# Attention by pairs of key heads, with the sums of the exponents from a product with ones

### Which function is being tuned?

```python
scores = einsum('bnqgrd,bnkgd->bngrqk', q, kb) * HEAD_DIM ** -0.5
scores = where(valid, scores - slopes * dist, NEG_BIG)
m = maximum(max(scores, -1), sink_l)
p = exp(scores - m)
probs = p / (sum(p, -1) + exp(sink_l - m))
out = einsum('bngrqk,bnkgd->bqgrd', probs, vb)
return out.reshape(B, S, 1024) @ w_o
```

### What does the change do?

The groups are taken in pairs: both key heads that share 128 partitions, for one query tile. A pair's scores alternate between the lower and the upper 64 partitions, and pairs 0 and 1 now stand inside the last four query products, two query heads at a time. The probabilities are not divided any more. Their sums come from a product of the turned exponents with a block of ones (the sink's column is turned along as one more key of the third chunk), which puts every sum into 64 partitions of a second PSUM bank; values and ones alternate between the two halves of the output partitions. VectorE then takes the reciprocal of the sums of a pair, multiplies, and splits the heads into high and low parts, which ScalarE and VectorE did before. The filler products ahead of the softmax are gone, the scores' buffer holds six groups instead of three, and the banks of the output projection are shifted by one.

```diff
-            def normalise(gi):
-                dve.wait_ge(exp_ready, GROUP * (gi + 1))
-                dve.wait_ge(dve_step, step(dve.reciprocal(srec[:, gi % 3, :], ssum[:, gi % 3, :])))
-                for r in range(GROUP):
-                    part = probs[:, gi % 3, r, 0:KEYS]
-                    ins = dve.tensor_scalar(part, part, srec[:, gi % 3, r:r + 1], None, ALU.mult)
...
-            def scores(gi):
-                i, rr, s = GROUPS[gi]
-                rows = slice(s * HD, (s + 1) * HD)
+            def scores(q, r):
+                i, rr, _ = GROUPS[2 * q]
                 pe.wait_ge(kv_kept, 4)
-                for r in range(GROUP):
-                    e = GROUP * gi + r
-                    pe.wait_ge(q_kept, GROUP * rr + r + 1)
+                pe.wait_ge(q_kept, GROUP * rr + r + 1)
+                for s in range(2):
+                    rows, e = slice(s * HD, (s + 1) * HD), 2 * (GROUP * q + r) + s
                     if e >= 3:
                         pe.wait_ge(score_kept, e - 2)
                     pe.matmul(bank[e % 3][0:QT, 0:KEYS], qT[rows, GROUP * rr + r, QT * i:QT * (i + 1)],
                               kT[rows, rr, 1 + QT * i:1 + QT * i + KEYS], start=True, stop=True
                               ).then_inc(score_done, 1)
...
+            def weigh_values(q, j):
...
+                if j == 0 and q >= 1:
+                    pe.wait_ge(heads_scaled, q)
+                pe.wait_ge(probs_T_kept, 6 * q + 2 * j + 2)
+                for s in range(2):
+                    other = 1 - s
+                    pe.matmul(bank[TURN_OUT[0]][s * HD:(s + 1) * HD, 0:GROUP * QT],
+                              V[0:m, 3 * i + j, (2 * rr + s) * HD:(2 * rr + s + 1) * HD], probs_T[0:m, s, j, :],
+                              start=j == 0, stop=j == 2).then_inc(av_done, 1)
+                    pe.matmul(bank[TURN_OUT[1]][other * HD:(other + 1) * HD, 0:GROUP * QT],
+                              one_cols[0:keys, :], probs_T[0:keys, other, j, :],
+                              start=j == 0, stop=j == 2).then_inc(av_done, 1)
...
             for c in range(KT):
-                tile(G_Q + c, [(B_Q + c, 0, KT)], NQ, x_at(Q0, NQ))
+                def rows_between(k):
+                    if k in (2, 5):
+                        scores((c - HALF_KT) // 2, 2 * (c % 2) + k // 3)
+
+                tile(G_Q + c, [(B_Q + c, 0, KT)], NQ, x_at(Q0, NQ), between=rows_between if c >= HALF_KT else None)
...
-            stay_warm(WARM_IN_SOFTMAX, TURN_IN[0])
-            for gi in range(NG):
-                turn_probs(gi)
-                if gi + 2 < NG:
-                    scores(gi + 2)
-                weigh_values(gi)
...
+            for q in range(PAIRS):
+                for part in range(GROUP):
+                    if part < 3:
+                        turn_probs(q, part)
+                    if q + 2 < PAIRS:
+                        scores(q + 2, part)
+                    if part >= 1:
+                        weigh_values(q, part - 1)
...
-                    act.activation(row, row, ACT.Exp, scale=-1.0, bias=nmax[:, gi % 3, r:r + 1],
-                                   accum_out=ssum[:, gi % 3, r:r + 1]).then_inc(exp_ready, 1)
+                    act.activation(row, row, ACT.Exp, scale=-1.0, bias=nmax[:, gi % AHEAD, r:r + 1]).then_inc(exp_ready, 1)
...
+            def heads_split(q):
...
+                dve.wait_ge(av_done, 12 * (q + 1))
+                dve.wait_ge(dve_step, step(dve.reciprocal(inverse[:, :], bank[TURN_OUT[1]][:, 0:GROUP * QT])))
+                dve.tensor_tensor(heads[:, :], bank[TURN_OUT[0]][:, 0:GROUP * QT], inverse[:, :], ALU.mult).then_inc(heads_scaled, 1)
...
+                dve.tensor_copy(XH[where], parts).then_inc(att_hi, 1)
...
+                dve.tensor_tensor(XL[where], parts, XH[where].bitcast(F32), ALU.subtract).then_inc(att_lo, 1)
```

More of the change, by code:

```diff
@@ L94 @@
 WARM_AT_START, WARM_IN_CONV, WARM_IN_NORM, WARM_IN_TURNS = 14, 9, (18, 18, 18, 11, 11), 2
-WARM_IN_SOFTMAX = 6
+AHEAD = 6
 PIECE = 1024
@@ L174, in build_program @@
             V = sb("v_rows", [KCH, 6, NKV * HD], where=a)
-            probs = sb("probs", [QT, 3, GROUP, KEYS + 1], where=a)
+            probs = sb("probs", [QT, AHEAD, GROUP, KEYS + 1], where=a)
+            one_cols = sb("ones_by_keys", [KCH, HD], where=a)
+            inverse = sb("one_over_sums", [P, GROUP * QT], where=a)
+            heads = sb("heads", [P, GROUP * QT], where=a)
             probs_T = sb("probs_t", [KCH, 2, 3, GROUP * QT], where=a)
@@ L204, in build_program @@
         sink_neg = sb("minus_sink", [P, NH])
-        nmax = sb("minus_max", [QT, 3, GROUP])
-        ssum = sb("exp_sum", [QT, 3, GROUP])
-        srec = sb("one_over_sum", [QT, 3, GROUP])
+        nmax = sb("minus_max", [QT, AHEAD, GROUP])
         bank = [ctx.enter_context(nc.psum_tensor(f"bank{i}", [P, 512], F32)) for i in range(8)]
@@ L282, in build_program @@
         exp_ready = sem("exp_ready")
-        probs_ready = sem("probs_ready")
+        key_ones_set = sem("ones_by_keys_set")
+        heads_scaled = sem("heads_scaled")
         probs_turned = sem("probs_turned")
         probs_T_kept = sem("probs_t_kept")
-        av_done = sem("av_done")
+        av_done = sem("values_and_sums_done")
         att_hi = sem("attention_hi_ready")
@@ L297, in build_program @@
         POOL_LOWS = (2, 4, 6)
+        HALF_KT = KT // 2
         TURN_IN, TURN_OUT, TURN_PROBS = (4, 5), (6, 7), (4, 5, 3)
@@ L325, in build_program, with turned @@
         ffn_tiles(1)
-        tile_bank = [(3, 6, 7)[(g - G_Q) % 3] if G_Q <= g < G_O else g % 4 for g in range(len(tiles))]
-        GROUPS = [(i, rr, s) for i in range(2) for rr in range(2) for s in range(2)]
+        tile_bank = [g % 4 if g < G_Q else (3, 6, 7)[(g - G_Q) % 3] if g < G_O else (g - G_O + 1) % 4
+                     for g in range(len(tiles))]
+        GROUPS = [(i, rr, s) for rr in range(2) for i in range(2) for s in range(2)]
         NG = len(GROUPS)
+        PAIRS = NG // 2
+        def turned(gi):
+            return 6 * (gi // 2) + 5 + gi % 2
         def piece_lo(p):
@@ L460, in _, with set_sink @@
             split_x(2)
-            lows(B_K + LEAD, B_O + LEAD)
-            pool.wait_ge(sink_negated, 1)
[L463 to L468, removed]
+            def set_sink(gi):
+                _, rr, s = GROUPS[gi]
+                if gi >= AHEAD:
+                    pool.wait_ge(probs_turned, turned(gi - AHEAD))
+                h = head_of(rr, s, 0)
+                pool.tensor_copy(probs[:, gi % AHEAD, :, KEYS], sink_neg[0:QT, h:h + GROUP]).then_inc(sink_set, 1)
+            lows(B_K + LEAD, B_Q)
+            pool.memset(one_cols[:, :], 1.0).then_inc(key_ones_set, 1)
+            pool.wait_ge(sink_negated, 1)
+            for gi in range(AHEAD):
+                set_sink(gi)
+            lows(B_Q, B_O + LEAD)
+            for gi in range(AHEAD, NG):
+                set_sink(gi)
             lows(B_O + LEAD, B_UP1 + LEAD)
@@ L511, in three, with tile @@
                 return pe.matmul(both, wh, x, start=False, stop=True)
-            def tile(g, pieces, n, moving, h_before=None, closed_first=False):
+            def tile(g, pieces, n, moving, h_before=None, closed_first=False, between=None):
                 total = sum(m for _, _, m in pieces)
@@ L519, in tile @@
                     for k in range(m):
+                        if between is not None:
+                            between(k)
                         if h_before is not None:
@@ L717, in scores, with turn_probs @@
                               ).then_inc(score_done, 1)
[L719 to L722, removed]
+            def turn_probs(q, j):
+                c0, m = CHUNKS[j]
+                m += j == 2
+                for s in range(2):
+                    gi, u = 2 * q + s, 6 * q + 2 * j + s
+                    if j == 0:
+                        pe.wait_ge(exp_ready, 2 * GROUP * (q + 1) - 1 + s)
+                    if u == 2:
+                        pe.wait_ge(q_kept, KT - 1)
                     if u >= 3:
@@ L725, in turn_probs @@
                     for r in range(GROUP):
-                        mm = pe.transpose(bank[TURN_PROBS[j]][0:m, QT * r:QT * (r + 1)],
-                                          probs[:, gi % 3, r, c0:c0 + m], ident[0:QT, 0:QT])
+                        mm = pe.transpose(bank[TURN_PROBS[u % 3]][0:m, QT * r:QT * (r + 1)],
+                                          probs[:, gi % AHEAD, r, c0:c0 + m], ident[0:QT, 0:QT])
                     mm.then_inc(probs_turned, 1)
[L730 to L740, removed]
+            def weigh_values(q, j):
+                i, rr, _ = GROUPS[2 * q]
+                m = CHUNKS[j][1]
+                keys = m + (j == 2)
+                if j == 0 and q == 0:
+                    pe.wait_ge(q_kept, KT)
+                    pe.wait_ge(key_ones_set, 1)
+                if j == 0 and q >= 1:
+                    pe.wait_ge(heads_scaled, q)
```

(100 more changed lines are left out.)

### What does the profiler show before the change?

The page is one execution under the profiler, slowest core; times in us unless marked ns, Lnnn a source line. Parts: engine busy times, 40 slices in busy tenths (PEclk is TensorE's granted clock), DMA queues, the critical chain, the costliest instruction groups (busy, mean ns, idle before and its releaser), DMA issues. The chain is left out here.

```text
span 792.7 us, 11425 instructions; the slowest of 8 cores (781.7 to 792.7 us)
## 1 busy us (share of the span) xinstructions
PE 771.2 (97%) x4210; PEld 684.3 (86%) x4210; DVE 426.0 (54%) x967; ACT 422.1 (53%) x740; POOL 424.1 (53%) x280
## 2 busy tenths in 40 slices
PE   8999999899899999999999999999999999999996
PEld 5888786499689999999999999979756889999995
DVE  4876888662653433333341101071675768888654
ACT  4666667433444444444443222254576479888552
POOL 0688887364684445555545454527500575555560
PEclk9888888789999999999999999999999999999999
DMA  8411210033033333333333323313500638777671
GB/s 259 145 55 55 95 64 27 26 104 106 31 107 110 126 110 107 107 109 129 108 119 101 120 100 119 107 54 127 169 25 1 200 108 265 238 255 245 220 224 35
DMA packets 28827, 95.41 MB, mean 120 GB/s; under 512 B 3215, under 2 KB 5649, under 8 KB 28772
## 3 DMA queue, kind: packets, MB, share of 16 engines
q1 hardware_dynamic: 28740, 94.68, 36.3%
q0 software_dynamic: 32, 0.00, 0.0%
HBM read 93.98 MB, written 0.68 MB: 119 GB/s over the span
## 5 line engine op out<-in xcount | busy, mean ns | idle before, releaser
L388 POOL TENSOR_TENSOR w_lo<-raw_pieces,w_hi 128x1024 fp32r<-128x1024 f32 (+1 forms) x137 | 323.6, 2367 | 257.8 <-ACT w_hi L773 257.3
L773 ACT ACTIVATE w_hi<-raw_pieces 128x1024 fp32r<-128x1024 f32 x176 | 181.6, 1034 | 79.6 <-PE bank L505 52.9
L503 PE MATMUL bank<-x_hi_lo,w_hi 128*128 128x424 f32 (+1 forms) x504 | 186.0, 369 | 0.0
L504 PE MATMUL bank<-x_hi_lo,w_hi 128*128 128x424 f32 (+1 forms) x504 | 185.0, 367 | 0.0
L505 PE MATMUL bank<-x_hi_lo,w_lo 128*128 128x424 f32 (+1 forms) x504 | 184.8, 367 | 0.0
L508 PE MATMUL bank<-x_hi_lo,w_hi 128*128 128x332 f32 x413 | 113.8, 348 | 0.3 <-POOL x_hi_lo L441 0.3
L503 PEld LDWEIGHTS bank<-x_hi_lo,w_hi 128*128 128x128 f32 x504 | 98.3, 195 | 5.6 <-issue 1.7
L504 PEld LDWEIGHTS bank<-x_hi_lo,w_hi 128*128 128x128 f32 x504 | 98.6, 196 | 3.6
L505 PEld LDWEIGHTS bank<-x_hi_lo,w_lo 128*128 128x128 f32 x504 | 98.4, 195 | 3.5
L509 PE MATMUL bank<-x_hi_lo,w_lo 128*128 128x166 f32 x413 | 99.4, 241 | 0.0
L508 PEld LDWEIGHTS bank<-x_hi_lo,w_hi 128*128 128x128 f32 x413 | 78.0, 189 | 2.3 <-issue 1.7
(11 more groups left out here) (118 smaller groups left out, 1179.5 us busy)
## 6 DMA issues: line engine op xcount, KB each, us to landing
raw_pieces<-pieces SPq DMA_DIRECT2D x160, 512.0 KB, 3.9
raw_pieces<-pieces SPq DMA_DIRECT2D x16, 384.0 KB, 3.3
x_now<-x_t SPq DMA_DIRECT2D x8, 227.0 KB, 7.0
raw_pieces<-pieces SPq DMA_DIRECT2D x4, 256.0 KB, 6.3
y_t<-x_now SPq DMA_DIRECT2D x8, 83.0 KB, 2.3
mask_sb<-token_mask SPq DMA_DIRECT2D x1, 227.0 KB, 4.4
dist_sb<-distance SPq DMA_DIRECT2D x1, 220.5 KB
tables_sb<-tables SPq DMA_DIRECT2D x1, 216.5 KB, 4.3
```

What stands on the lines that cost most here:

```text
L388: pool.tensor_tensor(WL[:, p % RING, 0:n], raw[:, p % RAW, 0:n], WH[:, p % RING, 0:n].bitcast(F32), ALU.subtract).then_inc(w_lo[False], 1)
L503: pe.matmul(out, wh, x[:, 0], start=first, stop=False)
L504: pe.matmul(out, wh, x[:, 1], start=False, stop=False)
L773: act.activation(WH[:, p % RING, 0:n], raw[:, p % RAW, 0:n], ACT.Copy).then_inc(w_hi, 1)
```

### How fast was the old version?

| what | value |
|---|---|
| time, three runs | 795.58, 795.14, 785.73 us, median 795.14 |
| the profiled execution | 794.65 us, span of its slowest core 792.7 us |
| spans of the eight cores | 781.7 to 792.7 us |
| granted TensorE clock, core 2 (the slowest) and core 0 | 0.957 and 0.988 |
| TensorE busy | 771.2 us (97%) |
| VectorE, ScalarE, GpSimd busy | 426.0, 422.1, 424.1 us |

### Faster or slower?

Change in run time: +0.86%.

The changed kernel took 795.63 us (median of 20 runs) against 788.55 us for the kernel before (20 runs): a ratio of 1.0086, 95% interval 1.0055 to 1.0117, so slower by some 7 us. By that measure the change took 795.1 us (13 of 20) against 786.9 us before (11 of 25, from the series of the experiments).

A forecast was written before the change was run, and what follows sets the result against it. TensorE was taken to bound the attention core: 10 us off scores plus 1.3 us of filler gave 11 us, about half given back, leaving 6 us, from 795 to 789 us; range 779 to 802 us.

The forecast's parts named there:

- the two halves of the array overlap: Attention core: neighbouring products on different array halves run together; scores fall from 19.5 to about 10 us, ones cost nothing.
- the rival of 808 us: Attention core: halves do not overlap, ones cost 14.6 us less 1.3 us of filler; no chance of its own given.
- the wide reciprocal is like other wide passes: VectorE, per pair: the 332-column reciprocal sized like other wide passes, since four elements took 173 ns, mostly fixed cost.
- The four passes of a pair: VectorE, per pair: a reciprocal, a product and two splitting passes over 332 columns, some 2 us.
- 11 us come off TensorE and about half is given back: TensorE, attention core: 10 us from scores plus 1.3 us of filler saved, about half lost again, leaving 6 us.
- biasing among the queries: VectorE, last four query products: 16 x 0.57 us of biasing, one part of the half given back.
- switches of the array: TensorE: switching between halves and whole array costs something, part of the half given back; not sized separately.
- uncovered copies: Last two pairs: no scores left to hide the copies behind, part of the half given back; not sized separately.
- the 6 us left: Whole kernel: net gain after about half is given back, from 795 to 789 us.
- The filler's 1.3 us: TensorE, ahead of the softmax: removing the filler products saves 1.3 us.
- only work or gaps on TensorE move the end: Attention core, 38.8 us: TensorE is never idle and bounds it; only changes to its work or gaps count.
- The level of 795 us: Whole kernel before the change: the starting time from which the forecast subtracted 6 us.

### Why was the prediction wrong?

The prediction was 789 us, 6 us faster than its 795 us of before; the measured change is about 7 us slower, a ratio of 1.0086 (1.0055 to 1.0117). The main cause: the wide reciprocals and a table load, both now in TensorE's way, leave it idle four times for 1.2 to 1.5 us in the attention core and the first output products, and on some cores its granted clock then falls from 2.4 to 1.2 GHz for some 10 and 7 us. In the profiled run the stage from the first kept queries to the first turn of the output projection took 65.0 us before on every core; after, 66.0 us on the four cores that kept the clock, 67.3 us on one that lost it once, and 73.6 us on three that lost it twice. With useless products put into the holes, and nothing else changed, it took 66.0 us on all eight, at a clock of 1.00.

- *That the two halves of the array overlap, so that the scores fall from 19.5 to about 10 us and the ones cost nothing*: the overlap was right, and with it the rival of 808 us (no overlap, 14.6 us of ones less 1.3 us of filler) is out; the size of the gain on the scores was not (see the third point). Two heads of scores took 0.74 us where they had taken 2 x 0.61, and two value and two ones products 1.27 us, hardly more than two value products before (2 x 0.61). The Trainium skill, "TensorEngine Tiling (Array Packing)", section "Theoretical Speedup", states up to twice the speed where a dimension is 64 or less; this trace agrees, with 1.65 and 1.92 times.
- *That the wide reciprocal is like other wide passes, since four elements took 173 ns and that is mostly fixed cost*: this step failed. 332 columns took 2.23 us, the product behind it 0.50 us. Four elements tell nothing of the price of each. The Trainium skill, "VectorE: DVE Perf Modes", section "First, the fixed hardware budget", says that a reciprocal runs as an iterated division, with a repeat count of 8; no row shows the iteration, but the price fits it, with 2.23 us (6.7 ns a column) against 0.50 us (1.5 ns a column). The four passes of a pair took 3.6 us where some 2 had been put down. I had also put it at nothing in the sum, as off the path; it stands between the last value product of a pair and the banks, the biasing and the output steps that wait for it, so TensorE waited three times.
- *That 11 us come off TensorE and about half is given back, to biasing among the queries, switches of the array and uncovered copies*: the 6 us left came out near, the terms did not. With the reciprocals replaced by copies and the table load last, the stage took 61.3 us on all eight cores, 3.7 us under before, with one hole of 1.5 us left (see the last section): 5.2 us without it. Counted on TensorE's timeline from one product's start to the next, without idle time, the scores took 13.2 us there against 19.7 before, so 6.6 us came off and not 9.5. The filler's 1.3 us came off as put down. The ones cost 0.4 us, the turns 1.5 us more, the products of the projections 1.1 us more, and the idle time grew by 1.1 us. How much of this is switches and how much waiting for copies is not shown. Biasing gave back little among the queries: that stretch grew by 1.2 us, from 22.5 to 23.7, but it now holds 16 products of scores in 6.3 us where it held 8 in 5.3, biasing's waits included. The table load, which the change moves ahead of the third pair, was missing from the sum: 1.5 us of hole.
- *That only work or gaps on TensorE move the end*: true as far as it went, but a gap was priced at its own length. The clock had been 1.00 through the whole stage before, and I carried it over. That is the larger mis-sized term, put at nothing: the reciprocals and the table load made the stage 66.0 us instead of 61.3, 1.0 us longer than before, and the lower clock added another 7.6 us on the cores that set the time. With copies instead of reciprocals, the one hole of 1.5 us that was left still cost 3.2 us more on seven of eight cores, 64.5 against 61.3 us.
- *The level of 795 us*: the three times of before that the forecast started from had a median of 795.14 us, the 20 of the comparison one of 788.55 us. So the 789 us was a forecast of some 782.5 in the measured terms, and that the measured 795.63 us lies within the range of 779 to 802 is luck.

### What carries over to other kernels?

Where a change replaces dense TensorE work by overlapped half products, the engine has less to hide its waits behind: follow each new wait at its own length, and then ask what the clock does after it, since a fall on any one core sets the time of all. Size a vector operation by a row of its own kind with many columns, not by a row of four. If a hole cannot be closed, filling it with products on zeros is worth a try: here it cost no time (66.0 us, as on the cores that had kept their clock without it) and kept the clock at 2.4 GHz on all eight cores.

### What did the hardware show that was not expected?

A fall of the clock depended on more than the length of the hole. With copies in place of the reciprocals, one hole of 1.51 us among turns and half products was followed by a fall on seven of eight cores; with the table load last too, a hole of 1.51 us between whole-array products of the output projection was followed by none, the clock staying at 1.00 on all eight cores. Whole-array products around a hole are no safeguard, though: in the changed kernel, core 3 kept 1.00 through three holes and fell only behind the fourth, which stood between the same products of the output projection, to 0.50 in the stretch from 606 to 608 us:

```profile
604.23 0.42 PE L524 MATMUL bank<-x_hi_lo,w_hi 128*128 128x332 f32 x1 [1.53 <-DVE x_hi_lo L1365]
```

What decides was not settled.

In the kernel with copies and the table load last, the hole came from one pass of VectorE, which took 2.04 us instead of 0.33 us. VectorE, core 1:

```profile
592.65 0.33 DVE L1362 CAST x_hi_lo<-heads 128x332 fp32r<-128x332 f32 x1
...
598.79 2.04 DVE L1362 CAST x_hi_lo<-heads 128x332 fp32r<-128x332 f32 x1
```

GpSimd, same core:

```profile
598.27 2.37 POOL L396 TENSOR_TENSOR w_lo<-raw_pieces,w_hi 128x1024 fp32r<-128x1024 f32 x1 [26.27 <-ACT w_hi L810]
```

The cast was issued while GpSimd subtracted, and it ended 0.2 us after the subtraction. With copies alone, on core 0, a cast issued 0.35 us before the end of such a subtraction took 0.53 us and also ended 0.2 us after it. The Trainium skill, "SBUF — State Buffer", section "Who interferes with whom", says that a cast in a two-port mode and GpSimd exclude each other for a whole instruction; these times agree, though no row shows the mode of the cast.
